# Odd chunks' blocks on opposite rows: more TensorE tiles for the A products and for the doubling of the triangular inverse

### What does this kernel compute?

```python
def rwkv7_time_mix(p, ...):            # p: (B, T, SHIFT_WIDTH) projected columns
    ...
    def step(state, inp):
        r_t, w_t, k_t, v_t, kk_t, a_t = inp
        sa = jnp.einsum('bhvk,bhk->bhv', state, -kk_t)
        state = (state * w_t[:, :, None, :]
                 + sa[..., None] * (kk_t * a_t)[:, :, None, :]
                 + v_t[..., None] * k_t[:, :, None, :])
        return state, jnp.einsum('bhvk,bhk->bhv', state, r_t)
    ...
def reference(x, norm_gain, w_in, ...):
    ...
        u = rms_norm(h, norm_gain[layer])
        p = jnp.einsum('btd,dc->btc', u, w_in[layer].astype(f32))
        q = rotary(to_heads(p[..., 0:ATTN_WIDTH]))
        k = rotary(to_heads(p[..., ATTN_WIDTH:2 * ATTN_WIDTH]))
        v = to_heads(p[..., 2 * ATTN_WIDTH:3 * ATTN_WIDTH])
        y_a = moba_attention(q, k, v).transpose(0, 2, 1, 3).reshape(b, t, ATTN_WIDTH)
        y_a = y_a * jax.nn.silu(p[..., 3 * ATTN_WIDTH:4 * ATTN_WIDTH])
        y_b = rwkv7_time_mix(...)
        y_b = y_b * jax.nn.silu(p[..., B_GATE_START:])
        h = h + jnp.einsum('btc,cd->btd', jnp.concatenate([y_a, y_b], axis=-1), w_out[layer].astype(f32))
    return rms_norm(h, final_gain).astype(x.dtype)
```

### Which lines change?

In odd chunks the products that make A and R write head `par` to rows `64 * (1 - par)`, in even chunks to rows `64 * par` as before (`rows_of`). The A products of an even and an odd chunk are issued in turn, into two banks, so that they go over four tiles of 64x64 and not two. Units are numbered by odd and even chunks (`place_of`), and each stage of the doubling handles all 16 units at once, an even and an odd one in turn: Y1 and U1 on eight tiles of 32x32 and not four, Y2 and U2 on four and not two. T1 is computed only for the 32 rows that U2 reads, on four tiles, and VectorE adds it in four pieces. T's blocks of odd chunks come back from DRAM to rows 32 further or earlier within the head's 64, in transfers of their own (16 for T, 8 for U; 16 in all before). The order changes to fit, and U2 of all units stands ahead of R of chunk 0.

```diff
     ("w", "ga", 3), ("on", "dve", "lo", 19), ("on", "dve act", "take", "ga"),
-    ("w", "aq", 0), ("t_out",), ("on", "dve", "lo", 20), ("bonus", 0), ("bonus", 1), ("scatter", 0),
-    ("w", "aq", 1), ("gram", 0), ("scatter", 1),
-    ("w", "aq", 2), ("on", "dve", "lo", 22), ("scatter", 2),
-    ("w", "aq", 3), ("rot", "aq", 0), ("rot", "aq", 1), ("scatter", 3),
+    ("w", "aq", 0), ("t_out",), ("on", "dve", "lo", 20), ("bonus", 0), ("bonus", 1), ("scatter", 0, 0), ("scatter", 0, 1),
+    ("w", "aq", 1), ("gram", 0), ("scatter", 1, 0),
+    ("w", "aq", 2), ("on", "dve", "lo", 22), ("scatter", 1, 1), ("scatter", 1, 2),
+    ("w", "aq", 3), ("rot", "aq", 0), ("rot", "aq", 1), ("scatter", 1, 3),
     ("w", "ak", 0),
-    ("w", "ak", 1), ("Y1", 0), ("Y1", 1),
-    ("w", "ak", 2), ("T1", 0), ("U1", 0), ("qT", 0), ("qT", 1),
-    ("w", "ak", 3), ("T1", 1), ("U1", 1), ("rot", "ak", 0), ("Y2", 0),
-    ("w", "av", 0), ("U2", 0), ("R", 0), ("rot", "ak", 1),
-    ("w", "av", 1), ("SA", 0), ("vT", 1), ("bT", 1), ("Y2", 1), ("kT", 0), ("kT", 1), ("S", 0), ("gram", 1),
-    ("w", "av", 2), ("norm", 0), ("norm", 1), ("St", 0), ("Yc", 0), ("U2", 1),
+    ("w", "ak", 1), ("Y1",), ("qT", 0),
+    ("w", "ak", 2), ("on", "pe", "T1"), ("qT", 1), ("U1",), ("on", "dve", "T1"),
+    ("w", "ak", 3), ("rot", "ak", 0), ("Y2",),
+    ("w", "av", 0), ("U2",), ("R", 0), ("rot", "ak", 1),
+    ("w", "av", 1), ("SA", 0), ("vT", 1), ("bT", 1), ("kT", 0), ("kT", 1), ("S", 0), ("gram", 1),
+    ("w", "av", 2), ("norm", 0), ("norm", 1), ("St", 0), ("Yc", 0),
...
                     put((item[0], 2 * item[1] + par), "aux")
+            elif item[0] in ("Y1", "U1", "U2"):
+                for odd in range(2):
...
+        def rows_of(c, par):
+            at = 64 * (par ^ c % 2)
+            return slice(at, at + 64)
+
+        def place_of(c):
+            return c % 2 * TT + c // 2
+
...
-                    for dst, src in ((t_inv, 0), (u_inv, 1)):
-                        for par in range(2):
-                            for b in (item[1],):
-                                u0, row, col = (par * 4 + b) * UNITS, 64 * par + BASE * b, BASE * (b if src else b % 2)
-                                sp.dma_start(dst[row:row + BASE, :, col:col + BASE],
-                                             t_scratch[u0:u0 + UNITS, src, :].rearrange("u (i j) -> i u j", i=BASE)
-                                             ).then_inc(s_scatter, 16)
+                    for par in range(2):
+                        if item[1] == 0:
+                            for b in (2 * item[2], 2 * item[2] + 1):
+                                u0, row, col = (par * 4 + b) * UNITS, 64 * par + BASE * b, BASE * b
+                                sp.dma_start(u_inv[row:row + BASE, :, col:col + BASE],
+                                             t_scratch[u0:u0 + UNITS, 1, :].rearrange("u (i j) -> i u j", i=BASE)
+                                             ).then_inc(s_scatter_u, 16)
+                        else:
+                            b = item[2]
+                            for odd in range(2):
+                                u0, row, col = (par * 4 + b) * UNITS, 64 * par + BASE * (b ^ 2 * odd), BASE * (b % 2)
+                                us = slice(8 * odd, 8 * odd + 8)
+                                sp.dma_start(t_inv[row:row + BASE, us, col:col + BASE],
+                                             t_scratch[u0 + us.start:u0 + us.stop, 0, :].rearrange("u (i j) -> i u j", i=BASE)
+                                             ).then_inc(s_scatter_t, 16)
...
                     act.wait_ge(ya_done, a[0] + 1)
+                    taken(act, "U2", 0)
                     taken(act, "U2", 1)
                     A(y_hi[:, a[0], :], banks[PLACE[item][0]][:, 0:SEQ], ACT.Copy).then_inc(ya_hi, 1)
                 elif kind in ("Y1", "Y2"):
                     act.wait_ge(s_const, 16)
                     if kind == "Y2":
-                        copy_out(item, y_sb[:, 8 * a[0]:8 * a[0] + 8, 2 * BASE:C], filled32)
+                        copy_out(item, y_sb[:, :, 2 * BASE:C], lambda b: b[:, :].rearrange("p (u c) -> p u c", c=2 * BASE))
                     else:
                         act.wait_ge(y_zero, 1)
-                        copy_out(item, y_sb[:, 8 * a[0]:8 * a[0] + 8, BASE:2 * BASE], filled16, scale=cn("row_mask")[:, 0:1])
+                        for odd in range(2):
+                            copy_out(("Y1", odd), y_sb[:, 8 * odd:8 * odd + 8, BASE:2 * BASE], filled16,
+                                     scale=cn("row_mask")[:, 0:1])
...
                 elif kind == "R":
                     c = a[0]
                     bank = full_bank(dve, item)
-                    d = d_neg[:, c * PAIRS:(c + 1) * PAIRS].unsqueeze(2).to_broadcast([P, PAIRS, C])
+                    d = d_neg[:, place_of(c) * PAIRS:(place_of(c) + 1) * PAIRS].unsqueeze(2).to_broadcast([P, PAIRS, C])
...
-                    half = a[0]
                     if kind == "T1":
 
-                        b, turn = PLACE[("U1", half)]
-                        dve.wait_ge(filled[b], turn + 1)
-                    bank = full_bank(dve, item)
-                    us = slice(8 * half, 8 * half + 8)
-                    if kind == "T1":
-                        d = t_inv[:, us, 0:BASE]
-                        ins = V.tensor_tensor(d, filled16(bank), d, ALU.add)
-                    elif kind == "U1":
+                        taken(dve, "U1", 0)
+                        taken(dve, "U1", 1)
+                        bank = full_bank(dve, item)
+                        for odd in range(2):
+                            for par in range(2):
+                                r = rows32(par, odd)
+                                d = t_inv[r, 8 * odd:8 * odd + 8, 0:BASE]
+                                product = bank[r, 8 * odd * BASE:8 * (odd + 1) * BASE].rearrange("p (u c) -> p u c", c=BASE)
+                                ins = V.tensor_tensor(d, product, d, ALU.add)
+                        empty(ins, item)
+                        return
+                    for odd in range(2):
+                        bank, us = full_bank(dve, (kind, odd)), slice(8 * odd, 8 * odd + 8)
                         for par in range(2):
-                            for b in range(2):
-                                r = rows32(par, b)
-                                d = u_inv[r, us, 2 * BASE * b + BASE:2 * BASE * b + 2 * BASE]
-                                ins = V.tensor_tensor(d, filled16(bank)[r], d, ALU.add)
-                    else:
-                        for par in range(2):
-                            r = rows32(par, 0)
-                            ins = V.tensor_copy(u_inv[r, us, 2 * BASE:C], filled32(bank)[r])
-                    empty(ins, item)
+                            if kind == "U1":
+                                for b in range(2):
+                                    r = rows32(par, b)
+                                    d = u_inv[r, us, 2 * BASE * b + BASE:2 * BASE * b + 2 * BASE]
+                                    ins = V.tensor_tensor(d, filled16(bank)[r], d, ALU.add)
+                            else:
+                                r = rows32(par, 0)
+                                ins = V.tensor_copy(u_inv[r, us, 2 * BASE:C], filled32(bank)[r])
+                        empty(ins, (kind, odd))
                 elif item in (("take", "ga"), ("take", "gb")):
 
...
-            def a_matrix(half):
-                bank = free_bank(pe, ("A", half))
+            def a_matrix():
+
+                both = [free_bank(pe, ("A", odd)) for odd in range(2)]
                 pe.wait_ge(kr_done, 2)
                 pe.wait_ge(bk_done, 2)
                 for n in range(8):
-                    c, p = 2 * half + n // PAIRS, n % PAIRS
-                    u = p * CHUNKS + c
-                    for par in range(2):
-                        ins = mm(bank[rows(par), n * C:(n + 1) * C], kr[rows(par), u, 0, :], bk[rows(par), u, 0, :],
-                                 start=True, stop=True)
-                fill(ins, ("A", half))
+                    t, p = n // PAIRS, n % PAIRS
+                    for odd in range(2):
+                        c = 2 * t + odd
+                        u = p * CHUNKS + c
+                        for par in range(2):
+                            ins = mm(both[odd][rows_of(c, par), n * C:(n + 1) * C], kr[rows(par), u, 0, :], bk[rows(par), u, 0, :],
+                                     start=True, stop=True)
+                        if n == 7:
+                            fill(ins, ("A", odd))
...
-            def double16(kind, half, lhs, rhs):
-
-                bank = free_bank(pe, (kind, half))
+            def units_in_turn():
+
                 for n in range(8):
-                    u = 8 * half + n
+                    for odd in range(2):
+                        yield n, odd, 8 * odd + n
+
+            def double_y1():
+
```

(109 more changed lines are left out.)

### What does the profiler show before the change?

One profiled execution on the slowest core, in us unless ns is written; L12 is line 12 of the kernel. 1 busy time (PEld: TensorE's weight loads), 2 busy tenths in 40 slices (PEclk: granted clock), 3 DMA queues, 4 the chain that ended last, 5 costly groups with the idle time before them and its releaser, 6 DMA issues.

```text
span 183.6 us, 4845 instructions
## 1 busy us (share of the span) xinstructions
PE 173.6 (95%) x1972; PEld 151.0 (82%) x1972; DVE 119.8 (65%) x294; ACT 94.0 (51%) x182; POOL 88.0 (48%) x52
## 2 busy tenths in 40 slices
PE   7899999999999998999998999998999999999980
PEld 6789999899999886888886878796888797888870
DVE  0797758958323899990226859477546869865681
ACT  4794999743427750224635057562624378261342
POOL 4047548999765833036997304522055053654000
PEclk9999999999999999999999999999999999999998
DMA  6999734677278523799565700523003403530033
GB/s 218 305 342 367 265 130 132 200 224 278 48 129 325 187 104 75 193 178 300 171 223 195 226 14 2 138 94 118 2 11 109 118 0 114 187 161 0 4 114 114
DMA packets 14742, 28.08 MB, mean 153 GB/s; under 512 B 7552, under 2 KB 7936, under 8 KB 14720
## 3 DMA queue, kind: packets, MB, share of 16 engines
q1 hardware_dynamic: 14576, 27.57, 47.6%
q10 hardware_dynamic: 144, 0.20, 0.3%
HBM read 25.93 MB, written 1.84 MB: 151 GB/s over the span
## 4 chain that ended last, share of the span: by engine, by line
PE 61%; DVE 10%; DMA 9%; ACT 7%; issue 5%; POOL 3%; SPq 2%; ACTq 0%; DVEq 0%
PE bank L1166 13%; PE bank L1168 12%; PE bank L1167 12%; DMA a_scratch<-kk 4%; DMA w_raw<-in_ga 3%; POOL w_lo L530 3%; PE bank L1387 2%; DMA xt<-in_x 2%; DVE blk L833 2%; ACT w_hi L562 2%; PE bank L1430 2%; SPq L485 2%; DVE blk L836 2%; PE bank L1482 1%; PE bank L1406 1%
## 5 line engine op out<-in xcount | busy, mean ns | idle before, releaser
L530 POOL TENSOR_TENSOR w_lo<-w_raw,w_hi 128x1024 fp32r<-128x1024 f32 x34 | 81.9, 2422 | 71.1 <-ACT w_hi L562 71.1
L562 ACT ACTIVATE w_hi<-w_raw 128x1024 fp32r<-128x1024 f32 x39 | 41.1, 1060 | 32.8 <-DMA w_raw<-in_ak 14.0
L1166 PE MATMUL bank<-u_hi,w_hi 128*128 128x256 f32 x144 | 41.5, 288 | 0.0
L1167 PE MATMUL bank<-u_hi,w_lo 128*128 128x256 f32 x144 | 40.7, 283 | 0.0
L1168 PE MATMUL bank<-u_lo,w_hi 128*128 128x256 f32 x144 | 40.7, 283 | 0.0
L1166 PEld LDWEIGHTS bank<-u_hi,w_hi 128*128 128x128 f32 x144 | 27.6, 191 | 1.1 <-POOL w_lo L530 0.4
L1167 PEld LDWEIGHTS bank<-u_hi,w_lo 128*128 128x128 f32 x144 | 27.6, 192 | 0.0
L1168 PEld LDWEIGHTS bank<-u_lo,w_hi 128*128 128x128 f32 x144 | 27.6, 192 | 0.0
L1166 PE MATMUL bank<-w_hi,u_hi 128*128 128x512 f32 x48 | 19.5, 406 | 0.0
L1167 PE MATMUL bank<-w_hi,u_lo 128*128 128x512 f32 x48 | 18.7, 391 | 0.0
L1168 PE MATMUL bank<-w_lo,u_hi 128*128 128x512 f32 x48 | 18.7, 390 | 0.0
(11 more groups left out here) (217 smaller groups left out, 315.0 us busy)
## 6 DMA issues: line engine op xcount, KB each, us to landing
w_raw<-in_wo SPq DMA_DIRECT2D x8, 512.0 KB, 3.6
w_raw<-in_k SPq DMA_DIRECT2D x4, 512.0 KB, 6.2
w_raw<-in_r SPq DMA_DIRECT2D x4, 512.0 KB, 5.1
w_raw<-in_v SPq DMA_DIRECT2D x4, 512.0 KB, 4.4
w_raw<-in_ga SPq DMA_DIRECT2D x4, 512.0 KB, 6.3
w_raw<-in_aq SPq DMA_DIRECT2D x4, 512.0 KB, 7.9
w_raw<-in_ak SPq DMA_DIRECT2D x4, 512.0 KB, 4.9
w_raw<-in_av SPq DMA_DIRECT2D x4, 512.0 KB, 5.7
```

What stands on the lines that cost most here:

```text
L530: nc.gpsimd.tensor_tensor(w_lo[n % SLOTS][:, :, :], w_raw[n % RAW_SLOTS][:, :, :], w_hi[n % SLOTS][:, :, :].bitcast(f32), ALU.subtract).th ...
L562: A(w_hi[n % SLOTS][:, :, :], w_raw[n % RAW_SLOTS][:, :, :], ACT.Copy).then_inc(hi_done, 1)
L1166: mm(out, a_hi, b_hi, start=first, stop=False, skip_group_check=True)
L1167: mm(out, a_lo, b_hi, start=False, stop=False, skip_group_check=True)
```

### How long did it take before?

| | before |
|---|---|
| time, median of 3 runs | 186.18 us (185.66 to 186.57) |
| the profiled execution's own time | 185.7 us |
| its span | 183.6 us |
| TensorE (PE) busy | 173.6 us, 95% |
| VectorE (DVE) busy | 119.8 us, 65% |
| ScalarE (ACT) busy | 94.0 us, 51% |
| GpSimd (POOL) busy | 88.0 us, 48% |
| mean granted TensorE clock | 0.996 |
| chain that ended last, by engine | PE 61%, DVE 10%, DMA 9%, ACT 7%, issue 5%, POOL 3%, SP queue 2% |

### What happened to the run time?

The edit cost 2.2% of the run time.

The changed kernel takes 190.24 us (median of 4 runs, 188.18 to 190.84) against 185.92 us before: a ratio of 1.022, with a 95% interval of 1.017 to 1.028. It is slower by some 4 us where 2 us less were forecast.

A forecast was written before the change was run, and what follows sets the result against it. TensorE, busy 173.6 of 183.6 us, was taken to bound the kernel where the change acts. The terms -0.6 (T1) - 1.2 (Y2, U2) - 0.6 (Y1, U1) - 0.2 (A) + 0.5 (later waits) = -2.1 us gave 184.1 us, 182.5 to 185.7.

The forecast's parts named there:

- the bound: Whole kernel: TensorE, busy 173.6 of 183.6 us, bounds it where the change acts; every us saved there comes off the end.
- the saving that was called nearly certain: Doubling: T1 drops from 64 products to 32, 0.6 us less, nearly certain; Y2 and U2 on four tiles save 1.2.
- The even odds on Y1 and U1: Doubling, eight tiles: 1.2 us less if tiles set the price, nothing if instruction issue does; even odds, counted 0.6 us.
- The A products: Products making A: 2.0 us on two tiles may become 1.0 on four; most becomes waiting, so 0.2 us counted.
- SyncE issues 24 small transfers in place of 16; both have room: SyncE's queue, beside VectorE's extra 0.6 us for T1 in four pieces: both engines have room for the added work.
- the forecast priced U2 at 0.60 us a half: Doubling, kernel before: about 0.60 us for each half of Y2 and of U2, 2.4 us together.
- The forecast's own rival: Doubling: tiles sharing rows or columns don't overlap, one wait stalls Y2 and U2 by 1.5 us; 187.1 us; slower 0.06.

### Why was the prediction wrong?

**The outcome.** Forecast were 184.1 us (182.5 to 185.7) and a gain; measured were 190.24 us, 2.2% slower. The main cause is that two stops of TensorE, 2.3 and 2.0 us, and some 10 us at half its clock came in, against 1.5 us saved. The first stop came from SyncE's queue: the added small transfers held up the weight loads, and with them ScalarE's copy of Y1. In the second, inside U1, TensorE had used up its instructions. With the transfers of before and T1 parted from U1 by a piece of the projections, the same tiles and the same smaller T1 took 183.4 us against 185.21 (ratio 0.989; T of the odd chunks then lands on its old rows, the amount of work being the same).

**What was right: the bound, and most of the saving that was called nearly certain.** The forecast said that TensorE sets the end from 70 us on, that T1 would save 0.6 us and Y2 with U2 1.2 us on twice the tiles. In the kernel without the two stops all five stages took 4.6 us, where they had taken 6.1: 1.5 us saved of these 1.8. T1 took 0.70 us and not 1.2; Y2 and U2 took 0.60 and 0.84 us, where their halves had summed to 2.4.

**The even odds on Y1 and U1: nothing was saved.** The forecast counted half of 1.2 us. On eight tiles Y1 still took 1.25 us for its 128 records and U1 1.19, 9.3 to 9.8 ns a record, as on four. The clock shows it too: in the changed kernel 122 records of U1 ran at half clock in about 1.3 us, 10.7 ns each. A price that stays when the tiles are doubled and, on eight tiles, nearly stays when the array's clock is halved is not the array's; it fits the issue of a matmul with its weight load. On four tiles it does not stay: with the old T1 and U1 in one burst, the last 70 of their records ran at half clock in 1.07 us, some 15 ns each. So at the half clock eight tiles would pay. The Trainium skill, in "TensorE: Matmul & The Clock Gate", section "Measured speedup vs the span model", gives about 4 ns for each further tile as issue overhead. Counting a record and its weight load as two instructions, the 9.3 to 9.8 ns here are 4.7 to 4.9 ns each, close to that.

**The A products: nearly right, with a saving of nothing.** The forecast was that of 1.0 us saved on four tiles only 0.2 would be seen. They took 1.1 us and not 2.0, but the copy of A to DRAM was issued 3.16 us after their start, against 3.14 before, since VectorE evicts the banks one behind the other; and Y1 began at 85.10 us against 85.23.

**The step that failed first: "SyncE issues 24 small transfers in place of 16; both have room".** The queue issues in order, and the weights' loads stand in it. Each small transfer takes some 0.45 us of it. With eight in a row ahead of the next load and 24 in all, the loads of ak and av went out 2.9 and 3.6 us late. The first load of av stands behind all of them in either order, so its 3.6 us are the price of the eight that were added (8 x 0.45); the order alone was not tried. ScalarE, in its own fixed order, stood waiting for the weights of av with the copy of Y1 behind them, and TensorE stood 2.3 us before T1. The kernel before, given only the 24 transfers, took 187.22 us against 185.88 and waited 2.1 us there. When ScalarE copied Y1 ahead of those weights, the wait was gone with the loads still late, and the kernel took 188.06 us.

**The step that the forecast did not have: the supply of instructions.** T1, the transposes and U1 stand close together, 392 instructions (196 matmuls with a weight load each) in about 3 us. TensorE stopped inside U1 behind 122 of 128 records, where nothing in the program waits. With 32 matmuls and their weight loads added at the start of the kernel the stop moved to behind record 90, exactly 32 records. So the stop falls at a fixed count of instructions, as it would where a block of them ends. Where two such stops were seen in one kernel, 254 instructions lay between them, and from one to the end of the next 4.3 us passed (90.55 to 94.82 us). In the kernel before, T1 and U1 of half the units are parted from the other half by 2.9 us of projections, and only 0.6 us of such a stop showed, in U2:

```profile
PE bank L1440 <- issue: 0.6, 1, 0.6
```

That wait was there to be read; the forecast priced U2 at 0.60 us a half without it. Put into one burst, its own old T1 and U1 cost a stop of 2.4 us and took it to 190.9 us. In every trace a transfer of the instruction queue begins 2.0 to 3.4 us before such a stop ends. The Trainium skill, in "Runtime: NRT & Kernel Launch", section "Instruction fetch mechanics", has the instruction memory refilled in blocks of 16 KiB, 256 instructions, with the next fetched while the current one runs. These runs agree with the size of the block. The same section calls the cost of crossing a block "mostly hidden"; here the measurement decides otherwise, with 1.6 to 2.7 us in the open wherever small products used up a block in 1.3 to 2.3 us. Counted back by 128 matmuls, each with its weight load, the time from the start of a block to the end of the stop behind it is 3.5 to 5.2 us; this is an estimate from the nine stops of these traces.

**The forecast's own rival.** The way named for "slower" was that tiles which share rows or columns don't overlap, and that one wait for all units stalls TensorE, 187.1 us. The tiles do overlap: a record of the A products took 17 ns on four tiles (1.1 us for 64) where it had taken 31 on two. The wait did come, but not from joining the units: with the transfers of before, all units joined, it was gone.

**The clock.** It multiplied the loss. From 93 to 103 us, from just behind the end of T1 on, the granted clock was 0.50, and the piece of the projections in that stretch took 5.4 us and not 2.9. With the saving, the sum is 2.3 + 2.0 + 2.5 - 1.5 = 5.3 us, beside 5.2 between the two spans. That it comes out so near is in part luck: the transposes, U1 and Y2 took about 1 us more at the half clock (3.4 us against 2.3 in the kernel without the stops), and the stop of 0.6 us in the old U2 is gone; neither is in the sum. That a stop costs twice is not certain: in the kernel with only the transfers changed, TensorE stood for 2.1 us and the clock stayed at 1.00. Why it held there and fell after 2.3 us in the changed kernel is open.

### What carries over to other kernels?

Count instructions as well as their work: where TensorE is to run a few hundred tiny matmuls, put long ones between them, so that some 256 instructions last about 5 us, or it runs out of code (2.9 us of projections between two groups still left stops of 0.4 to 0.7 us here). A queue that also carries the weights is on the path: keep small transfers spread between the loads, and let no eviction that TensorE waits for stand behind a weight that it does not need yet. More tiles pay for 32 columns, where a record on two tiles took 19 ns and on four 9.4 (Y2) to 13 (U2), and no longer for 16 at full clock, where a record takes about 9.5 ns on four tiles as on eight.

### What was not expected of the hardware?

- TensorE's instructions come in blocks, and a block that is used up in 1.3 to 2.3 us is followed by a stop of 1.6 to 2.7 us. In the changed kernel's trace one transfer of the instruction queue began in the half microsecond before the stop that starts at 95.0 us (window 94.5 to 95.0; queue and kind: packets, MB, share):

```profile
q8 instruction: 1, 0.02, 12.4%
```

- On eight tiles a matmul record of 32x16 with its weight load costs 10.7 ns at the half clock and 9.3 at the full one.
- A stop of 2.1 us left the clock at full in one kernel, and stops of 2.4 to 2.7 us had it at half before they were over in three others.
